# A fixed timetable for the modulation product, and loops written out, in a two-block transformer kernel

## The chip, the core and the metric

The kernel runs on one core of a Trainium2 chip. The metric is the device time of one execution in microseconds, as the median of three runs: 2840.77 us (2834.28 to 2845.24). Five engines take part, each with its own list of instructions that it works through in order: TensorE (PE, with its weight loads PEld), VectorE (DVE), ScalarE (ACT), GpSimd (POOL, idle here but for four small fills) and SyncE (SP), which only issues DMAs. They are tied together by semaphores alone: an instruction may wait until a semaphore has a value, and what stands behind it on its engine waits with it.

## What is computed

Two transformer blocks over 256 tokens of width 2048, all in float32. The first has a gated linear recurrence beside windowed attention and a feed-forward part with a squared ReLU; the second has differential attention beside indexed sparse attention and a gated feed-forward part. The second block's norms are modulated by a vector that is computed from an input `c`, independent of the tokens:

```python
def second_block(x, c, ..., w_ada, b_ada, ...):
    mod = jax.nn.silu(c) @ w_ada[l] + b_ada[l]          # (1, 2048) @ (2048, 12288)
    shift_a, scale_a, gate_a, shift_f, scale_f, gate_f = jnp.split(mod, 6, axis=-1)
    h = rms_norm(x, g_attn_pre[l]) * (1.0 + scale_a[:, None]) + shift_a[:, None]
    ...                                                  # attention, gate_a
    h = rms_norm(x, g_ffn_pre[l]) * (1.0 + scale_f[:, None]) + shift_f[:, None]
    ff = (jax.nn.silu(h @ w_gate[l]) * (h @ w_up[l])) @ w_down[l]
    x = x + gate_f[:, None] * rms_norm(ff, g_ffn_post[l])
```

The product with `w_ada` reads 96 MB of weights for one row of results. It is called the modulation product here.

## The kernel before

**The stream of panels.** Nearly all the time goes into products with large weights. A weight panel is 512 rows by 512 columns (1 MB). `load` on SP brings panel p into slot p mod 4 of `raw`; it waits on `wl_ready` until both halves of panel p-4 have been worked up. A panel is two halves of 128 x 1024. For each half, `feed` on ACT makes `wh`, the weights rounded to fp32r; `feed` on DVE makes `wl`, the rest (`raw - wh`); then `step` on PE runs 8 pairs of matmuls on it, one of 512 columns with `wh` (L436) and one of 256 with `wl` (L437). `wh` and `wl` have four slots of a half each, and `feed` runs four halves ahead of PE: in the loop over a step's halves, at half h, ACT and DVE prepare half h + 4, for which ACT waits until PE is done with half h (`half_used`). A step is four panels (eight halves; in one stage a step of four is followed by one of two, in the last one of three), and gives four tiles of 128 output features in PSUM. At a step's end ACT copies one part of each tile (`copy_halves`), DVE adds the other (`total`, L1274), and in the feed-forward layers both go on to make the next operand (L1741, L1745, L1157, L1750).

**The stages**, in order: L1 (11 steps, first input projection), recurrence and attention, LGY (8 double steps: gates and output projections), L4 (4 steps), LF1 (32 steps: four times four steps up, `w_up`, and four down, `w_down`), L7 (11 steps), second attention, L8 (4), LF2 (2 x 12 + 10 steps).

**The modulation product** runs beside this on DVE. It has 12 chunks of 1024 columns, and a chunk 16 adds: `ada_add(chunk, k)` adds 128 x 1024 weights times a value per partition to `ada_acc` (L1662, the first one L1659). Number the adds n = 16 chunk + k. Weights for add n lie in slot k mod 4 of a ring of four (`ada_w`, `ada_more`). `ada_load` on SP (L238) brings them in; it waits on `ada_used` until add n-4 is done, since that one used the same slot. After a chunk's last add, `ada_sums` on PE sums `ada_acc` over the partitions (8 matmuls of one column, L453) into a bank of PSUM, and `ada_close` on DVE reads that bank into `mod` (L1668). PE waits on `ada_read` for that before it begins the step that writes this bank again.

Where these stand before: chunk 0 in the last four double steps of LGY, chunks 1 to 8 in LF1 (one in each four steps), 9 in L7, 10 and 11 in LF2. In LF1 `ADA_HALVES` puts adds 0 to 3 at halves 0, 2, 5, 7 of a chunk's first step, and so on, and the last four at halves 0 to 3 of the fourth; the sums come after half 5 of the fourth step, their reading on DVE at half 7, behind the `feed` there. Each load of panel 4s + k in LF1 is followed on SP by the load for add 4s + k, which waits for the add of four places before.

**Loops.** L1, LGY, LF1, L7, L8 and LF2 use loops on the engines (`Fori`), each with a body of two to twelve steps: the register holds the round, and a branch leads back.

Of the kernel before, what the change touches and what calls it, by code (L numbers as in the profile page):

```python
# [78 lines left out]
ADA_HALVES = [{0: 0, 2: 1, 5: 2, 7: 3}, {0: 4, 2: 5, 5: 6, 7: 7}, {0: 8, 2: 9, 5: 10, 7: 11}, {0: 12, 1: 13, 2: 14, 3: 15}]  # L79
# [6 lines left out]
def build(nc, x, norm_mix, w_in, lb_logits, hg_norm, q_norm, k_norm, sinks, w_hg_out, w_at_out,  # L86
# [6 lines left out]
    with ctx:  # L93
# [24 lines left out]
        sq = at("sq", [P, 2, 4, T], F32, 184)  # L118
        ada_more1 = at("ada_more1", [P, 2, 1024], F32, 184)
        ada_more2 = at("ada_more2", [P, 2, 1024], F32, 156)  # L120
# [17 lines left out]
        ada_ring1 = [ada_w[:, 0, :], ada_w[:, 1, :], ada_more1[:, 0, :], ada_more1[:, 1, :]]  # L138
        ada_ring2 = [ada_w[:, 0, :], ada_w[:, 1, :], ada_more2[:, 0, :], ada_more2[:, 1, :]]
# [81 lines left out]
        def _(sp):  # L221
            slots = raw[:].rearrange("p s (k n) -> p s k n", k=KT_PANEL)

            def load(p, slot, parts):


                sp.wait_ge(wl_ready, 2 * p + 2)
                for n, (c0, width, src) in enumerate(parts):
                    inc = 16 if n < len(parts) - 1 else PANEL_INC - 16 * n
                    sp.dma_start(slots[:, slot, :, c0:c0 + width], src).then_inc(raw_loaded[slot], inc)  # L230

# [3 lines left out]
            def ada_load(chunk, k, ring):  # L235

                sp.wait_ge(ada_used, 16 * chunk + k + 1)
                sp.dma_start(ring[k % 4], w_ada_2[0, k * P:(k + 1) * P, bass.ds(1024 * chunk, 1024)]  # L238
                             ).then_inc(ada_loaded[k % 4], 16)
# [5 lines left out]
            with sp.Fori(0, 5) as i:  # L245
# [6 lines left out]
            for i in range(2):  # L252
                for s in range(4):
# [9 lines left out]
                    if (i, s) == (0, 3):  # L263
                        sp.wait_ge(sem("swa_out_lo"), 8)
                    if 3 <= 4 * i + s < 7:
                        for k in range(4):
                            ada_load(0, 4 * (4 * i + s - 3) + k, ada_ring1)
# [3 lines left out]
            def plain(lay, w, steps):  # L271

                with sp.Fori(0, steps // 2) as i:
# [6 lines left out]
            sp.wait_ge(sem("hs_lo"), 2 * ND)  # L280
            wup = kview(w_up)
            wdn = w_down[0].rearrange("(k p) n -> p k n", p=P)
            with sp.Fori(0, 4) as c:
                for s in range(4):
                    for k in range(4):
                        load(LF1.panel + 32 * c + 4 * s + k, k,
                             [(0, 512, ks(wup, k)[:, :, bass.ds(2048 * c + 512 * s, 512)])])
                        ada_load(2 * c + 1, 4 * s + k, ada_ring2)
                for s in range(4):
                    for k in range(4):  # L290
                        load(LF1.panel + 32 * c + 16 + 4 * s + k, k,
                             [(0, 512, wdn[:, bass.ds(16 * c + 4 * k, 4), 512 * s:512 * s + 512])])
                        ada_load(2 * c + 2, 4 * s + k, ada_ring2)
            for s in range(10):
                for k in range(4):
                    load(L7.panel + 4 * s + k, k, [(0, 512, ks(win2, k)[:, :, 512 * s:512 * s + 512])])
                    if (s, k) == (2, 0):
                        sp.wait_ge(sem("rooted"), 2)
                    if 2 <= s <= 5:
                        ada_load(9, 4 * (s - 2) + k, ada_ring1)  # L300
# [5 lines left out]
            with sp.Fori(0, 2) as c:  # L306
                for s in range(8):
                    for k in range(4):
# [3 lines left out]
                        if s and k < 2:  # L312
                            if (s, k) == (1, 0):
                                sp.wait_ge(sem("squares_read"), 4)
                            ada_load(c + 10, 2 * s - 2 + k, ada_ring1)
                for s in range(4):
                    for k in range(4):
                        load(LF2.panel + 48 * c + 32 + 4 * s + k, k,
                             [(0, 512, wd2[:, bass.ds(16 * c + 4 * k, 4), 512 * s:512 * s + 512])])
                        if s == 0 and k < 2:  # L320
                            ada_load(c + 10, 14 + k, ada_ring1)
# [29 lines left out]


# [62 lines left out]
        def _(pe):  # L415
            def step(p, dp, t, dt, tiles, rhs, panels=4, split=None, ada=None, ada_at=5, ada_before=None, between=None):
# [3 lines left out]
                if ada_before is not None:  # L420
                    pe.wait_ge(ada_read, ada_before)
                pe.wait_ge(tile_summed, 4 * (t + dt) + 4)
                last = len(tiles) - 1
                for h in range(2 * panels):
# [17 lines left out]
                    if ada is not None and h == ada_at:  # L442
                        ada_sums(ada, t + 1, dt)
# [21 lines left out]
            def norm_sums(k, t):  # L465

                if k in AT_ONCE:
                    for j in range(4):
                        pe.wait_ge(sem("squared"), 4 * k + j + 1)
                        for i in range(4):  # L470
                            mm = nc.tensor.matmul(ps[:, bank(t, 0), 0:T], ones[:], sq[:, j % 2, i, :],
                                                  start=(j == 0 and i == 0), stop=(j == 3 and i == 3))
                        mm.then_inc(sem("squares_read"), 1)
                else:
                    pe.wait_ge(tile_summed, 4 * t + 4)
                    pe.wait_ge(sem("squares_folded"), 2 * AHEAD.index(k) + 2)
                    for j in range(2):
                        if j:
                            pe.wait_ge(sem("squared"), 4 * k + 4)
                        for i in range(4):  # L480
                            mm = nc.tensor.matmul(ps[:, bank(t, 0), 0:T], ones[:], sq[:, j, i, :],  # L481
# [108 lines left out]
            with pe.Fori(1, 3) as i:  # L590
# [1382 lines left out]
```

## Time and profile before

| | |
|---|---|
| median of 3 runs | 2840.77 us |
| the profiled execution | 2840.2 us |
| its span, first to last instruction | 2838.4 us |
| PE busy | 2656.5 us (94%) |
| DVE busy | 1840.0 us (65%) |
| ACT busy | 1320.4 us (47%) |
| mean DMA rate | 197 GB/s |
| mean granted TensorE clock | 0.958 of full speed |

Busy times are of one engine and run beside each other. A busy PE counts from a matmul's start to its modelled end, and the ends overlap the next starts: a pair of L436 and L437 takes less than the sum of its two durations. The chain of the page follows the end of the execution back through what released what. The granted clock has two levels, 1 and 0.5 (2.4 and 1.2 GHz).

### The profile page before, as it was taken

To read this page: it belongs to the slowest core of one execution; us is meant where nothing else is said; L and a number is where in the kernel's file an instruction comes from. 1 tells how busy PE (TensorE), PEld (TensorE's weight loads), DVE (VectorE), ACT (ScalarE), POOL (GpSimd) and SP (SyncE) were. 2 spreads that over 40 slices of the span, in tenths; PEclk is the share of its full clock that TensorE was granted. 3 is DMA by queue.
4 is the path that set the end of the run, shared out by engine and by line. 5 is a ranking of instruction groups with operands and counts; after the bars stand their busy time and mean duration, and the time that the engine had idled before them with its cause. 6 is when DMAs were issued, how large, how long until landed. Compare 5 with 4: busy or idle time off the path is not lost.

```text
span 2838.4 us, 40209 instructions
## 1 busy us (share of the span) xinstructions
PE 2656.5 (94%) x14858; PEld 2292.6 (81%) x14858; DVE 1840.0 (65%) x2620; ACT 1320.4 (47%) x2027; POOL 0.2 (0%) x4
## 2 busy tenths in 40 slices
PE   7999779999999999999999999968899999999998
PEld 7888568888888888788888787747778888888887
DVE  5566455567686677677677675684566656665555
ACT  5455255445543344344344543354464435544444
POOL 0000000000000000000000000000000000000000
PEclk9999589999999999999999999989899999999999
DMA  7554015677676786677667484402366657765552
GB/s 251 196 188 155 0 51 187 202 230 253 210 262 244 254 288 231 235 256 272 241 243 273 171 285 155 159 1 100 123 203 228 219 172 239 239 209 178 187 191 89
DMA packets 329875, 558.45 MB, mean 197 GB/s; under 512 B 13526, under 2 KB 158128, under 8 KB 329176
## 3 DMA queue, kind: packets, MB, share of 16 engines
q1 hardware_dynamic: 326960, 552.26, 57.3%
q10 hardware_dynamic: 2728, 3.71, 0.4%
q8 instruction: 116, 1.90, 0.3%
q14 instruction: 71, 0.58, 0.1%
HBM read 551.72 MB, written 4.19 MB: 196 GB/s over the span
## 4 chain that ended last, share of the span: by engine, by line
PE 86%; DVE 7%; ACT 4%; issue 3%; DMA 1%; ACTq 0%; DVEq 0%; SPq 0%
PE ps L436 53%; PE ps L437 27%; ACT wh L830 1%; DVE ada_acc L1662 1%; DVE wl L1268 1%; PE ps L453 1%; PE ps L516 1%; DMA raw<-w_in 1%; PE ps L527 1%; DVE sm_cols L1383 1%; PE ps L727 1%; PE ps L504 0%; ACT ts L908 0%; PE ps L631 0%; PE ps L481 0%
## 5 line engine op out<-in xcount | busy, mean ns | idle before, releaser
L436 PE MATMUL ps<-hs,wh 128*128 128x512 f32 x4816 | 1707.0, 399 | 45.2 <-issue 18.6
L1268 DVE TENSOR_TENSOR wl<-raw,wh 128x1024 fp32r<-128x1024 f32 x856 | 1041.2, 1224 | 850.7 <-ACT wh L830 843.8
L830 ACT ACTIVATE wh<-raw 128x1024 fp32r<-128x1024 f32 x856 | 899.8, 1059 | 1223.1 <-PE ps L437 1204.2
L437 PE MATMUL ps<-hs,wl 128*128 128x256 f32 x4816 | 1355.2, 281 | 0.0
L436 PEld LDWEIGHTS ps<-hs,wh 128*128 128x128 f32 x4816 | 912.0, 189 | 266.3 <-issue 38.1
L437 PEld LDWEIGHTS ps<-hs,wl 128*128 128x128 f32 x4816 | 917.9, 191 | 1.2 <-issue 1.2
L436 PE MATMUL ps<-ff,wh 128*128 128x512 f32 x1728 | 612.0, 398 | 15.6 <-DVE mod L1668 15.6
L437 PE MATMUL ps<-ff,wl 128*128 128x256 f32 x1728 | 487.0, 282 | 0.0
L436 PEld LDWEIGHTS ps<-ff,wh 128*128 128x128 f32 x1728 | 327.0, 189 | 94.0 <-DVE wl L1268 14.7
L437 PEld LDWEIGHTS ps<-ff,wl 128*128 128x128 f32 x1728 | 329.4, 191 | 0.0
L842 ACT ACTIVATE te<-ps 128x256 f32<-128x256 f32 x445 | 132.6, 381 | 6.2 <-PE ps L437 6.2
L1274 DVE TENSOR_TENSOR ts<-ps,te 128x256 f32<-128x256 f32 x344 | 121.7, 416 | 6.8 <-ACT te L842 6.8
L1662 DVE SCALAR_TENSOR_TENSOR ada_acc<-ada_more,sm_cols,ada_acc 128x1024 f32<-128x1024 f32 x96 | 122.8, 1280 | 0.0
L1662 DVE SCALAR_TENSOR_TENSOR ada_acc<-ada_w,sm_cols,ada_acc 128x1024 f32<-128x1024 f32 x84 | 107.5, 1280 | 0.0
L527 PE MATMUL ps<-ident,smw 128*128 128x128 f32 x96 | 19.1, 370 | 38.0 <-DVE smw L1415 15.1
L1157 ACT ACTIVATE ff<-ts 128x256 fp32r<-128x256 f32 x64 | 22.8, 418 | 66.1 <-DVE ts L1745 66.1
L527 PEld LDWEIGHTS ps<-ident,smw 128*128 128x128 f32 x96 | 15.8, 193 | 41.4 <-DVE smw L1423 22.6
L938 ACT ACTIVATE smw<-smw,sm_cols 128x128 f32<-128x128 f32 x80 | 35.2, 441 | 26.4 <-DVE sm_cols L1392 26.4
L436 PE MATMUL ps<-ohg,wh 128*128 128x512 f32 x128 | 46.5, 398 | 0.0
L436 PE MATMUL ps<-oat,wh 128*128 128x512 f32 x128 | 46.5, 398 | 0.0
L1274 DVE TENSOR_TENSOR z<-ps,te 128x256 f32<-128x256 f32 (+2 forms) x101 | 35.7, 417 | 2.4 <-ACT te L842 2.4
L437 PE MATMUL ps<-ohg,wl 128*128 128x256 f32 x128 | 35.8, 280 | 0.0
(235 smaller groups left out, 1329.6 us busy)
## 6 DMA issues: line engine op xcount, KB each, us to landing
raw<-w_down SPq DMA_DIRECT2D x108, 1024.0 KB
raw<-w_in SPq DMA_DIRECT2D x80, 1024.0 KB
raw<-w_up SPq DMA_DIRECT2D x64, 1024.0 KB
ada_w<-w_ada SPq DMA_DIRECT2D x96, 512.0 KB, 4.6
ada_more<-w_ada SPq DMA_DIRECT2D x96, 512.0 KB, 4.1
raw<-w_gate SPq DMA_DIRECT2D x88, 512.0 KB
raw<-w_up SPq DMA_DIRECT2D x88, 512.0 KB
raw<-w_in SPq DMA_DIRECT2D x68, 512.0 KB
```

The source lines that it names most:

```text
L436: nc.tensor.matmul(ps[0:m, b, :], wh[:, slot, w0:w0 + m], x2, start=k == 0, stop=False)
L437: mm = nc.tensor.matmul(ps[0:m, b, 0:T], wl[:, slot, w0:w0 + m], x2[:, 0:T], start=False, stop=end)
L453: mm = nc.tensor.matmul(ps[:, bank(t, 0), j:j + 1], ada_acc[:, j * P:(j + 1) * P], ones[:, 0:1], start=True, stop=True)
L516: mm = nc.tensor.matmul(ps[:, m, QT[qt]], v["q"](g, m, qt), v["k"](g, m)[:, 0:KEYS[qt]], start=True, stop=True)
L527: mm = nc.tensor.transpose(ps[:, 4 + o, i * P:(i + 1) * P], src[:, i * P:(i + 1) * P], ident[:])
L727: nc.tensor.matmul(ps[:, b, 0:n * T], rot[:, w, :], z[:, t0:t0 + n, :].rearrange("p a t -> p (a t)"), start=True, stop=True).then_inc(sem( ...
L830: nc.scalar.activation(wh[:, h % WH_SLOTS, :], raw[:, slot, HALF * q:HALF * (q + 1)], ACT.Copy).then_inc(wh_ready, 1)
L842: nc.scalar.activation(te[0:m, n, :], ps[0:m, bank(t, n), T:2 * T], ACT.Copy).then_inc(half_copied, 1 if n < 3 and n < last else 4 - n)
L938: nc.scalar.activation(p, p, ACT.Exp, bias=nmx[:, g % 2, i:i + 1], accum_out=su[:, g % 2, i:i + 1]).then_inc(s["expd"], 1)
L1268: nc.vector.tensor_tensor(wl[:, h % WH_SLOTS, :], raw[:, slot, HALF * q:HALF * (q + 1)], wh[:, h % WH_SLOTS, :], ALU.subtract).then_inc(wl ...
L1274: nc.vector.tensor_tensor(dst, ps[0:m, bank(t, n), 0:T], te[0:m, n, :], ALU.add).then_inc(tile_summed, inc)
L1662: ins = nc.vector.scalar_tensor_tensor(out=ada_acc[:], in0=ring[k % 4], scalar=csil[:, k:k + 1], in1=ada_acc[:], op0=ALU.mult, op1=ALU.add)
```

## The change

Three things change.

1. All loops on the engines become Python loops, so each instruction stands once in the program, and waits and addresses are constants.
2. The modulation product gets a table of its own. Its 12 chunks lie in 48 steps: the last four double steps of LGY, the four of L4, the 32 of LF1 and steps 1 to 8 of LF2 (none in L7 any more). A chunk's adds stand at half 6 of the step before its first (add 0), at halves 0, 2, 4, 6 of its first three steps (adds 1 to 12), at half 7 of the third and at halves 0 and 1 of the fourth (13 to 15). `feed` on DVE looks up in `ADA_ADDED` whether an add follows it. The sums come after half 3 of the fourth step on PE, their reading at half 5 on DVE. PE's wait for the reading stays at the start of the next step.
3. The loads for the adds are issued by `load` itself: the load for add n+4 stands behind that of panel (half of add n + 4) // 2, from `ADA_LOADED`. Its wait is as before, until add n is done. Half h of panel p has the number 2p + h there, and add n stands behind the `feed` of the half four further on.

With it, `ada_more` has one place in memory, and `sq` gets two (`sq_first`, `sq_last`), by `squares_of`.

```diff
-ADA_HALVES = [{0: 0, 2: 1, 5: 2, 7: 3}, {0: 4, 2: 5, 5: 6, 7: 7}, {0: 8, 2: 9, 5: 10, 7: 11}, {0: 12, 1: 13, 2: 14, 3: 15}]
+ADA_STEPS = ([LGY.panel + 6 * s for s in range(4, 8)] + [L4.panel + 4 * s for s in range(4)]
+             + [LF1.panel + 4 * s for s in range(32)] + [LF2.panel + 4 * s for s in range(1, 9)])
+ADA_PLACES = [(-1, 6)] + [(s, h) for s in range(3) for h in (0, 2, 4, 6)] + [(2, 7), (3, 0), (3, 1)]
+ADA_SUMS, ADA_CLOSES = 3, 5
+def ada_half(chunk, step, h):
+    first = ADA_STEPS[4 * chunk] if step < 0 else ADA_STEPS[4 * chunk + step]
+    if step < 0:
+        first -= 6 if chunk == 0 else 4
+    return 2 * first + h
+ADA_ADDED = {ada_half(m, *ADA_PLACES[k]): 16 * m + k for m in range(12) for k in range(16)}
+ADA_LAST = LF2.panel + 5
+ADA_LOADED = {ADA_LAST: [160, 161, 162, 163]}
+for at_half, n in ADA_ADDED.items():
+    if n + 4 < 160 or 164 <= n + 4 < 192:
+        ADA_LOADED.setdefault((at_half + 4) // 2, []).append(n + 4)
+ADA_SUMMED = {ada_half(m, 3, ADA_SUMS): m for m in range(12)}
+ADA_CLOSED = {ada_half(m, 3, ADA_CLOSES): m for m in range(12)}
+ADA_BEFORE = {ADA_STEPS[4 * m + 3] + 4: m for m in range(12)}
@@ SP: load, at its end
+                for n in ADA_LOADED.get(p, []):
+                    ada_load(n)
@@ SP: ada_load
-                sp.wait_ge(ada_used, 16 * chunk + k + 1)
+                sp.wait_ge(ada_used, n + 1)
@@ SP: LF1 (the other stages likewise)
-            with sp.Fori(0, 4) as c:
+            for c in range(0, 4):
                 for s in range(4):
                     for k in range(4):
                         load(LF1.panel + 32 * c + 4 * s + k, k,
                              [(0, 512, ks(wup, k)[:, :, bass.ds(2048 * c + 512 * s, 512)])])
-                        ada_load(2 * c + 1, 4 * s + k, ada_ring2)
@@ PE: step
-                if ada_before is not None:
-                    pe.wait_ge(ada_read, ada_before)
                 pe.wait_ge(tile_summed, 4 * (t + dt) + 4)
+                if p + dp in ADA_BEFORE:
+                    pe.wait_ge(ada_read, ADA_BEFORE[p + dp] + 1)
...
-                    if ada is not None and h == ada_at:
-                        ada_sums(ada, t + 1, dt)
+                    if 2 * (p + dp) + h in ADA_SUMMED:
+                        ada_sums(ADA_SUMMED[2 * (p + dp) + h], t + 1, dt)
@@ DVE: feed, at its end
+                at_half = h + 2 * dp - 4
+                if at_half in ADA_ADDED:
+                    ada_add(ADA_ADDED[at_half] // 16, ADA_ADDED[at_half] % 16)
+                if at_half in ADA_CLOSED:
+                    ada_close(ADA_CLOSED[at_half])
```

On DVE, in LF1, the end of a chunk's third step and its fourth step (up) before. `wl` is a `feed`, `ada_acc` an add, `mod` the reading of the sums:

```order
L1268 TENSOR_TENSOR wl<-raw,wh 128x1024 [waits wh_ready] x2
L1662 SCALAR_TENSOR_TENSOR ada_acc<-ada_more_68,sm_cols,ada_acc 128x1024 [waits ada_used,ada_loaded3]
L1274 TENSOR_TENSOR ts<-ps,te 128x256 [waits half_copied] x4
...
L1268 TENSOR_TENSOR wl<-raw,wh 128x1024 [waits wh_ready]
L1662 SCALAR_TENSOR_TENSOR ada_acc<-ada_w,sm_cols,ada_acc 128x1024 [waits ada_used,ada_loaded0]
...
L1662 SCALAR_TENSOR_TENSOR ada_acc<-ada_more_68,sm_cols,ada_acc 128x1024 [waits ada_used,ada_loaded3]
L1268 TENSOR_TENSOR wl<-raw,wh 128x1024 [waits wh_ready] x4
L1668 TENSOR_TENSOR mod<-ps,cols 128x8 [waits ada_summed]
L1274 TENSOR_TENSOR ts<-ps,te 128x256 [waits half_copied] x4
```

The same place of the changed kernel:

```order
L1282 TENSOR_TENSOR wl<-raw,wh 128x1024 [waits wh_ready]
L1298 SCALAR_TENSOR_TENSOR ada_acc<-ada_w,sm_cols,ada_acc 128x1024 [waits ada_used,ada_loaded1]
L1310 TENSOR_TENSOR ts<-ps,te 128x256 [waits half_copied] x4
...
L1298 SCALAR_TENSOR_TENSOR ada_acc<-ada_more,sm_cols,ada_acc 128x1024 [waits ada_used,ada_loaded2]
L1282 TENSOR_TENSOR wl<-raw,wh 128x1024 [waits wh_ready]
L1298 SCALAR_TENSOR_TENSOR ada_acc<-ada_more,sm_cols,ada_acc 128x1024 [waits ada_used,ada_loaded3]
L1282 TENSOR_TENSOR wl<-raw,wh 128x1024 [waits wh_ready] x4
L1304 TENSOR_TENSOR mod<-ps,cols 128x8 [waits ada_summed]
L1282 TENSOR_TENSOR wl<-raw,wh 128x1024 [waits wh_ready]
L1295 TENSOR_SCALAR ada_acc<-ada_w,sm_cols 128x1024 [waits ada_summed,ada_loaded0]
```

Two of the four adds of the fourth step have gone, the reading stands two halves earlier, and the next chunk's first add follows before the step is over.

On SP, in LF1, the turn from `w_up` to `w_down` before. A `raw` row is a panel, an `ada` row the load for one add; the rows named ISA and REGISTER_ALU are the loop's registers and waits:

```order
L230 DMA raw<-w_up 128x4x512
L237 REGISTER_ALU
L238 ISA [waits ada_used]
L238 DMA ada_more_68<-w_ada 128x1024
L227 ISA
L230 ISA [waits wl_ready]
L230 DMA raw<-w_down 128x4x512
L237 ISA
L238 ISA [waits ada_used]
L238 DMA ada_w<-w_ada 128x1024
```

And of the changed kernel, which has a chunk's end there:

```order
L255 DMA raw<-w_up 128x4x512 [waits wl_ready]
L268 DMA ada_w<-w_ada 128x1024 [waits ada_used] x2
L255 DMA raw<-w_up 128x4x512 [waits wl_ready]
L268 DMA ada_more<-w_ada 128x1024 [waits ada_used] x2
L255 DMA raw<-w_up 128x4x512 [waits wl_ready]
L255 DMA raw<-w_down 128x4x512 [waits wl_ready] x2
L268 DMA ada_w<-w_ada 128x1024 [waits ada_used]
L255 DMA raw<-w_down 128x4x512 [waits wl_ready]
```

The two kinds of loads still alternate, with two pairs at a chunk's end. What is not in these rows is which add a load waits for: that is set by the number n in `ada_load` and by the panel behind which it stands.

## Rows read from the trace of the kernel before

**Rows 1.** Page, part 4: the chain that ended last, share by engine.
```profile
PE 86%; DVE 7%; ACT 4%; issue 3%; DMA 1%; ACTq 0%; DVEq 0%; SPq 0%
```
**Rows 2.** Waits of PE: line, waited for, us in total, times, longest.
```profile
PE ps L436 <- issue: 18.6, 4, 6.2
PE ps L436 <- DVE mod L1668: 18.1, 7, 2.7
PE ps L453 <- DVE ada_acc L1662: 6.8, 4, 1.9
```
**Rows 3.** Timeline, end of a chunk in LF1: start, us, instruction, [idle before].
```profile
1062.79 0.28 PE L437 MATMUL ps<-hs,wl 128*128 128x256 f32 x1
...
1065.33 0.16 DVE L1668 TENSOR_TENSOR mod<-ps,cols 128x8 f32 x1
...
1065.74 0.49 PE L436 MATMUL ps<-ff,wh 128*128 128x512 f32 x1 [2.67 <-DVE mod L1668]
```
**Rows 4.** Timeline, end of a chunk that is a loop's end too.
```profile
1164.40 0.79 PE L436 MATMUL ps<-hs,wh 128*128 128x512 f32 x1 [6.18 <-issue]
```
**Rows 5.** Timelines of SP and PE, LGY, 540 to 575 us.
```profile
554.26 5.98 SPq L238 DMA_DIRECT2D ada_more<-w_ada  x2
560.28 8.00 SPq L230 DMA_DIRECT2D raw<-w_in  x8
...
568.93 0.47 PE L436 MATMUL ps<-hs,wh 128*128 128x512 f32 x1 [1.30 <-DVE wl L1268]
```
**Rows 6.** Chain of waits, same place: start, us, what.
```profile
558.60 1.29 DVE ada_acc L1662
...
559.91 0.33 SPq L238
...
560.76 5.69 DMA raw<-w_in
...
566.47 1.07 ACT wh L830
...
567.56 1.24 DVE wl L1268
```
**Rows 7.** Timelines of DVE and SP, LF1, an add, its loads, and a step's end.
```profile
985.15 1.28 DVE L1662 SCALAR_TENSOR_TENSOR ada_acc<-ada_more,sm_cols,ada_acc 128x1024 f32<-128x1024 f32 x1
...
992.01 1.41 DVE L1274 TENSOR_TENSOR ts<-ps,te 128x256 f32<-128x256 f32 x4
...
997.53 1.23 DVE L1268 TENSOR_TENSOR wl<-raw,wh 128x1024 fp32r<-128x1024 f32 x1
998.68 1.28 DVE L1662 SCALAR_TENSOR_TENSOR ada_acc<-ada_w,sm_cols,ada_acc 128x1024 f32<-128x1024 f32 x1
...
986.59 0.35 SPq L238 DMA_DIRECT2D ada_more<-w_ada  x1
987.23 0.39 SPq L230 DMA_DIRECT2D raw<-w_up  x1
```
**Rows 8.** Busy time by windows, LF1; last columns granted clock, DMA share, GB/s.
```profile
991.50:992.50 1.00, 1.00 (x8) 0.86 (x7) 1.00 (x3) 0.00 (x0) 0.00 (x0) 1.00 0.72 277
992.50:993.50 1.00, 1.00 (x7) 0.91 (x6) 1.00 (x4) 0.00 (x0) 0.00 (x0) 1.00 0.55 57
```
**Rows 9.** The same for LGY, for L4 with LF1, and LF2's steps 1 to 8.
```profile
396.50:675.00 278.50, 272.44 (x1542) 236.19 (x1543) 168.71 (x222) 134.20 (x200) 0.00 (x0) 0.99 0.66 212
675.00:1558.60 883.60, 851.20 (x4764) 742.31 (x4762) 649.78 (x874) 380.72 (x530) 0.00 (x0) 0.97 0.71 249
...
2085.60:2268.50 182.90, 182.90 (x1037) 158.69 (x1036) 118.88 (x146) 89.60 (x130) 0.00 (x0) 1.00 0.68 227
```
**Rows 10.** Timeline of PE, LGY: a chunk's sums, all 16 matmuls as one row.
```profile
669.43 1.84 PE L453 MATMUL ps<-ones,ada_acc 128*128 128x1 f32 x16
```
**Rows 11.** Two windows of LF1 at either clock.
```profile
1056.00:1059.00 3.00, 3.00 (x11) 2.53 (x10) 0.00 (x0) 0.00 (x0) 0.00 (x0) 0.50 1.05 393
1076.00:1079.00 3.00, 3.00 (x19) 2.67 (x18) 1.97 (x2) 1.29 (x2) 0.00 (x0) 1.00 1.02 387
```

More of the change, by code:

```diff
@@ L76 @@
 WH_SLOTS = 4
-ADA_HALVES = [{0: 0, 2: 1, 5: 2, 7: 3}, {0: 4, 2: 5, 5: 6, 7: 7}, {0: 8, 2: 9, 5: 10, 7: 11}, {0: 12, 1: 13, 2: 14, 3: 15}]
+ADA_STEPS = ([LGY.panel + 6 * s for s in range(4, 8)] + [L4.panel + 4 * s for s in range(4)]
[16 more added lines that the diff above has]
+ADA_BEFORE = {ADA_STEPS[4 * m + 3] + 4: m for m in range(12)}
+ADA_BANKS = ([LGY.step + 15, L4.step + 4] + [LF1.step + 4 * m + 4 for m in range(8)]
+             + [LF2.step + 5, LF2.step + 9])
 RAW_SLOTS = 4
@@ L243, in _ @@
             sp.wait_ge(vectors_loaded, 16 * N_VECTORS)
-            with sp.Fori(0, 5) as i:
+            for i in range(0, 5):
                 for s in range(2):
@@ L271, in plain @@
             def plain(lay, w, steps):
-                with sp.Fori(0, steps // 2) as i:
+                for i in range(0, steps // 2):
                     for s in range(2):
@@ L305, in _ @@
             wd2 = w_down_2[0].rearrange("(k p) n -> p k n", p=P)
-            with sp.Fori(0, 2) as c:
+            for c in range(0, 2):
                 for s in range(8):
@@ L589, in _ @@
                 step(4 * s, 0, s, 0, FULL, from_hs, split=(sem("hs_lo"), 0) if s == 0 else None)
-            with pe.Fori(1, 3) as i:
+            for i in range(1, 3):
                 for s in range(2):
@@ L783, in _ @@
             attention(DSA, first=diff_norms)
-            with pe.Fori(0, 2) as i:
+            for i in range(0, 2):
                 for s in range(2):
@@ L795, in _ @@
             ff2_lo = sem("ff2_lo")
-            with pe.Fori(0, 2) as c:
+            for c in range(0, 2):
                 for s in range(8):
@@ L1041, in two_steps @@
                     copy_halves(t, 2 * i, p + 4, 8 * i)
-            with act.Fori(1, 3) as i:
+            for i in range(1, 3):
                 two_steps(L1, i)
@@ L1135, in mixed_high @@
                     nc.scalar.activation(hs[:, j, 0:T], z[:, Z_MIX + j, :], ACT.Copy).then_inc(sem("hs_hi"), 1)
-            with act.Fori(0, 2) as i:
+            for i in range(0, 2):
                 for s in range(2):
@@ L1168, in _ @@
             down(0)
-            with act.Fori(1, 3) as c:
+            for c in range(1, 3):
                 hidden(c)
@@ L1175, in _ @@
             hs_high(FILL_A, shift=norms[NORM_A][3])
-            with act.Fori(0, 3) as i:
+            for i in range(0, 3):
                 two_steps(L7, i)
@@ L1541, in two_steps @@
                     finish(i, s, t)
-            with dve.Fori(1, 3) as i:
+            for i in range(1, 3):
                 two_steps(L1, i, to_z)
@@ L1701, in mixed_low @@
                                             ).then_inc(sem("hs_lo"), 1)
-            with dve.Fori(0, 2) as i:
+            for i in range(0, 2):
                 for s in range(2):
@@ L1757, in _ @@
             ffn_steps(0, range(8), first=True)
-            with dve.Fori(1, 3) as c:
+            for c in range(1, 3):
                 ffn_steps(c, range(8))
@@ L1893, in accumulate @@
                     nc.vector.tensor_tensor(y, y, ts[:, n, :], ALU.add).then_inc(sem("ff_added"), 1)
-            with dve.Fori(0, 2) as c:
+            for c in range(0, 2):
                 for s in range(12):
```

125 lines of the change are left out of this document (47 added, 78 removed).

## The prediction

> **What bounds the kernel now.** I read the chain of waits first: PE holds 86% of it, DVE and ACT 11% together [rows 1]. So PE sets the time and the others count only where PE waits for them. The waits of PE come next: 18.1 us for the reading of the modulation sums (`mod`), 18.6 us of "issue" in four stretches, 6.8 us for a last add before its sums [rows 2]. The timeline shows what the first is: PE ends a chunk's last half, and the reading stands on DVE behind the `feed` that needs just that half, so PE idles 2.67 us before the next step [rows 3]. Where a round of LF1's loop ends at the same place the gap is 6.18 us [rows 4], 3.5 us more.
>
> SP's queue decides what the change brings. SP issues panels and add loads in one order; a load that waits holds all that follow. One stretch in LGY shows what that does: SP waits until 559.91 to issue loads for adds, then sends eight panel halves in a burst, and PE has a gap of 1.30 us [rows 5]. The chain there runs add, SP, DMA, ACT, DVE, PE: add at 558.60, load of the add 559.91, panel issued behind it, landed 566.45, `wh` from 566.47, `wl` from 567.56 [rows 6]. In the kernel before this closes only now and then, because the load in question waits for an add that was done long ago.
>
> **The waits that go.** The reading moves from half 7 to half 5. PE still has two halves to run (182.9 us for 64 halves in LF2 [rows 9], 2.86 us each, so 5.7 us), and the reading is there about 2.5 us after half 5. Ten waits of 2.5 to 2.8 us go (26 us), and a later one (at LF1's end) is followed by a norm anyway. The loops' back edges: 3.5 us at two rounds of LF1 [rows 3, 4], about 1 us at LF2, none seen elsewhere: 8 us. The low clock after such gaps (0.50 against 1.00, 11 against 19 matmuls in 3 us [rows 11]) would save some 15 us more. Alone, this would give 2840.2 - 26 - 8 - 15 = 2791 us. Code fetch rests on the row first: the branch costs 3.5 us where PE had stopped for the reading before it. The Trainium skill (Runtime: NRT & Kernel Launch, Instruction fetch mechanics) says a taken branch outside the two pages held forces a fetch. By that rule alone all seven rounds would cost it; the trace shows it in three.
>
> **The wait that is put in its place.** This is the large term. Add n stands behind the `feed` of half A + 4, A its half; the load for add n+4 stands on SP behind panel (A + 4)/2 = p, whose first half that very `feed` works up. It waits for add n. So panel p+1 is issued only after DVE has worked up the first half of panel p and done an add. SP used to run three panels ahead there; now it is at most one. In the order before, the load behind panel p waited for an add behind the `feed` of half 2p - 4, about four halves (11 us) earlier, and that is what covered the DMA. Behind the waiting load on SP stand all panels, and PE waits for these within two halves.
>
> The loop per panel, from add to next add: the add 1.28 us, 0.16 to SP (985.15 + 1.28 to 986.59) [rows 7]; DMA of 0.5 MB and of the panel's 1 MB behind it; ACT 1.06 and DVE 1.15 (wl from 997.53, add from 998.68 [rows 7]), with 0.06 between them. The DMA: issued 986.59, and traffic ends in the window from 992.5, at 57 GB/s of some 390, so near 992.65, 6.1 us [rows 8]; in LGY from 559.91 to 566.45, 6.5 us, where a panel has two issues [rows 6]. I take 6.2 and 6.5: the loop is P = 1.28 + 0.16 + 6.2 + 1.06 + 1.15 + 0.06 = 9.9 us per panel, 10.1 with two issues (558.60 to 567.56 + 1.15 directly [rows 6]). PE needs 5.7 us for a panel: it becomes the one that waits, some 4 us per panel. The work of DVE at a step's end (992.01 to 997.53, 5.5 us [rows 7]) lies in the DMA's shadow of 7.4 us less one `feed` of 1.15, so costs nothing; without that cover up to 2 us at each of 16 steps.
>
> What bears on the DMA part in the Trainium skill (DMA: Bandwidth & Descriptors, Anatomy of one DMA) is that DMA engines wait on no semaphore, the wait is on the issuing sequencer; the burst in [rows 5] agrees. The page's fit, 2.0 us plus bytes over 436 GB/s, would give 5.6 us for the 1.57 MB, P = 9.3 and some 3355 us; the trace's 6.1 and 6.5 decide against it.
>
> Per chunk of 16 panels: adds 0 to 12 are 12 loops. 12 to 13 is one `feed` and add more, 1.15 + 1.19 = 2.3 us. 13 to 14 is a loop, 14 to 15 again 2.3. From add 15 to the next add 0 panel 15 must come (add, DMA, ACT, DVE: 10.2 us until PE starts its first half), PE run that half (2.9), and ACT and DVE follow (2.2): 15.2, since panels 16 and 17 are not held. Sum: 13 P + 19.8 = 148.5 us at P = 9.9.
>
> - L4 and LF1, chunks 1 to 9: 9 x 148.5 = 1337 us against 883.6 [rows 9]: +453.
> - LF2 steps 1 to 8, chunks 10 and 11, P = 10.1: 2 x 151.5 = 303 against 182.9 [rows 9]: +120.
> - LGY, chunk 0: a double step has six panels and four adds, three loops and one such end, 3 x 10.1 + 15.4 = 45.7 against 34.3: +11.4, twice; the third with one add more +13.7; less the gaps of before like that of [rows 5], 4: +32. That LGY as a whole took 278.5 us [rows 9] is the frame for it.
> - Outside these: the reading's wait in L7 and two in LF2 (7.8), three sums of 1.84 [rows 10] that now lie in the chunks counted, a back edge of LF2: -14. The waits inside L4, LF1 and their back edges are in the 883.6.
> - Clock: before its sums PE waits for add 15. Half 26 starts with add 12, half 27 ends at 5.9, add 15 at 2.3 + 9.9 + 2.3 + 1.3 = 15.8: 10 us idle. After gaps of this kind the clock was at its low level (0.50 [rows 11]). The sums and two halves (7.6 us, from 1.5 us after add 15's start) have 1.1 us of cover before panel 15 comes; one or two low stretches of 3.4 us lose 1.4 to 3: 0.3 to 2 us a chunk, 13 us in all. Between the panels a low clock costs nothing as long as the 5.7 us stay below 9.9.
>
> Sum: 453 + 120 + 32 - 14 + 13 = +604, on 2840.2 us of the profiled execution (0.6 under the median, so the same): 3445 us. The other parts cost nothing: `ada_more` and `sq` only lie elsewhere, constants in place of registers shorten what the sequencers do beside PE, and the same instructions run on PE and DVE.
>
> **Rivals.**
> - *The slots cover it; faster.* If SP found the adds done when it comes to them, only the waits above would go: 2791 us, plus about 5 for last adds that come one us later before the sums: 2796. It decides by whether add n is done before the `feed` of half 2p - 5, at which panel p+1 could go. For it: four slots of `raw`. Against it: by its place the add comes five halves later than that, and [rows 6] shows the loop closed.
> - *Late once a step.* As in LGY before, where the held loads cost one gap of 1.30 us and then came in a burst [rows 5]: 48 steps of 1.3 to 2 us on 2796, about 2875. Against it: there the loads that were held stood in a block behind a double step; now each panel has one.
> - *The clock stays low.* With 4 us of idleness in 9.9, PE may be granted 1.2 GHz throughout; 19 against 11 matmuls [rows 11] makes a panel 9.9 to 10.3 us, the gaps vanish, and the sums and ends, where PE is on the path, stretch: a chunk near 166, 12 x 17 on top: 3650. Against it: once PE is busy without gaps, it came back to 1.00 by 1076 [rows 11].
>
> **Chances.** My forecast 0.88, late once a step 0.04, clock low 0.05, cover 0.03. The forecast's range: P from 9.4 to 10.3 over some 153 loops is -77 to +61 us; the clock -9 to +11; step ends out of cover up to +30: 3365 to 3540 us, and as it holds more than 8 in 10 it is the range given. Within 0.5% (14 us) is what a measurement of this kernel can hardly tell from no change. Faster has the cover case, 0.03; slower the other three, 0.96; same 0.01 from their edges.
>
> **What the profile after would show.** Right: PE's waits led by `wl` (L1282), 2 to 4 us each, well over a hundred of them, behind ACT waiting for DMA of `raw`; 12 waits of 8 to 10 us at the sums; none or almost none for `mod`; panels in LF1 about 9.9 us apart on SP, each issued right behind an add's load, and a chunk's readings 148 us apart; "issue" without its 6.2 us stretches; PE busy about 80%, mean clock below 0.9. Wrong: SP issuing panels two or more ahead; readings under 110 us apart; or a panel loop of 9.9 us with PE busy all through at the low clock. The size is wrong if the DMA part of the loop lands outside 5.7 to 6.6 us.

## The result

| | before | after |
|---|---|---|
| median | 2837.53 us (2830.2 to 2845.24, 4 runs) | 3545.87 us (3539.7 to 3555.21, 4 runs) |
| profiled execution | 2840.2 us | 3543.9 us |
| its span | 2838.4 us | 3542.1 us |
| PE busy | 2656.5 us (94%) | 2884.5 us (81%) |
| mean granted clock | 0.958 | 0.889 |

The ratio is 1.2495, with a 95% interval of 1.2468 to 1.2522. The change makes the kernel a quarter slower. The prediction was 3445 us with a range of 3365 to 3540: the direction and the mechanism were right, the size was 100 us short, and the time lies just outside the range.

### The profile page after: what moved, and what is told of

It reads as the page before. It is cut to its first block, busy times and chain, and to the rows that moved or that the text cites. A ratio compares the mean times of both kernels' runs of the same rounds, so it can differ in the third digit from the quotient of the medians.

```text
span 3542.1 us, 36689 instructions
## 1 busy us (share of the span) xinstructions
PE 2884.5 (81%) x14858; PEld 2455.1 (69%) x14858; DVE 1834.1 (52%) x2620; ACT 1297.3 (37%) x2021; POOL 0.2 (0%) x4
## 4 chain that ended last, share of the span: by engine, by line
PE 43%; DMA 28%; DVE 12%; ACT 7%; issue 7%; SPq 2%; ACTq 0%; DVEq 0%
PE ps L455 25%; DMA raw<-w_up 13%; PE ps L456 13%; DMA raw<-w_down 9%; DVE ada_acc L1298 6%; ACT wh L844 5%; DMA raw<-w_out 3%; DMA raw<-w_in 1%; SPq L268 1%; DVE wl L1282 1%; DMA raw<-w_at_out 1%; PE ps L472 1%; SPq L255 1%; PE ps L535 1%; PE ps L523 0%
## 5 line engine op out<-in xcount | busy, mean ns | idle before, releaser
L455 PE MATMUL ps<-hs,wh 128*128 128x512 f32 x4816 | 1829.4, 420 | 280.6 <-DVE wl L1282 255.9
L456 PE MATMUL ps<-hs,wl 128*128 128x256 f32 x4816 | 1406.1, 292 | 0.0
L455 PEld LDWEIGHTS ps<-hs,wh 128*128 128x128 f32 x4816 | 967.8, 201 | 544.1 <-DVE wl L1282 185.1
L456 PEld LDWEIGHTS ps<-hs,wl 128*128 128x128 f32 x4816 | 973.9, 202 | 1.2 <-issue 1.2
L455 PE MATMUL ps<-ff,wh 128*128 128x512 f32 x1728 | 677.5, 430 | 145.5 <-DVE wl L1282 145.5
L455 PEld LDWEIGHTS ps<-ff,wh 128*128 128x128 f32 x1728 | 358.9, 208 | 244.3 <-DVE wl L1282 97.0
L456 PE MATMUL ps<-ff,wl 128*128 128x256 f32 x1728 | 514.0, 297 | 0.0
L456 PEld LDWEIGHTS ps<-ff,wl 128*128 128x128 f32 x1728 | 361.1, 209 | 0.0
L472 PE MATMUL ps<-ones,ada_acc 128*128 128x1 f32 x192 | 39.9, 338 | 91.2 <-DVE ada_acc L1298 91.2
L472 PEld LDWEIGHTS ps<-ones,ada_acc 128*128 128x128 f32 x192 | 39.3, 312 | 94.4 <-issue 94.4
L455 PE MATMUL ps<-ohg,wh 128*128 128x512 f32 x128 | 51.1, 429 | 22.2 <-DVE wl L1282 22.2
L546 PE MATMUL ps<-ident,smw 128*128 128x128 f32 x96 | 18.9, 367 | 39.6 <-DVE smw L1452 16.2
L455 PEld LDWEIGHTS ps<-ohg,wh 128*128 128x128 f32 x128 | 26.3, 205 | 30.3 <-issue 15.4
```

The lines of the kernel that those rows point to most:

```text
L455: nc.tensor.matmul(ps[0:m, b, :], wh[:, slot, w0:w0 + m], x2, start=k == 0, stop=False)
L456: mm = nc.tensor.matmul(ps[0:m, b, 0:T], wl[:, slot, w0:w0 + m], x2[:, 0:T], start=False, stop=end)
L472: mm = nc.tensor.matmul(ps[:, bank(t, 0), j:j + 1], ada_acc[:, j * P:(j + 1) * P], ones[:, 0:1], start=True, stop=True)
L546: mm = nc.tensor.transpose(ps[:, 4 + o, i * P:(i + 1) * P], src[:, i * P:(i + 1) * P], ident[:])
```

## The profile after

The page, part 1, and the first row of part 4, the chain that ended last (compare [rows 1]):

```profile
PE 2884.5 (81%) x14858; PEld 2455.1 (69%) x14858; DVE 1834.1 (52%) x2620; ACT 1297.3 (37%) x2021; POOL 0.2 (0%) x4
...
PE 43%; DMA 28%; DVE 12%; ACT 7%; issue 7%; SPq 2%; ACTq 0%; DVEq 0%
```

PE holds 43% of the chain where it held 86%. DMA has come from 1% to 28%. DVE's and ACT's busy times are about what they were (1834 and 1297 us for 1840 and 1320), so they do no more work: they stand in a chain now. PE runs the same matmuls and is busy 228 us longer, with the mean granted clock at 0.889 in place of 0.958. The waits of PE (answering to [rows 2]):

```profile
PE ps L455 <- DVE wl L1282: 423.5, 136, 7.6
PE ps L472 <- DVE ada_acc L1298: 91.2, 11, 11.9
...
PE ps L455 <- issue: 7.9, 3, 5.2
```

PE waits 136 times for `wl`, 3.1 us each in the mean, and eleven times for a chunk's last add, 8.3 us in the mean. For the reading of the sums (`mod`) it waits no more, and the "issue" of 18.6 us is down to 7.9. What the change was to remove is removed; the waits for `wl` and for last adds have come to 515 us, from 14 before. They lie where the modulation product runs. The busy time by windows for LGY's last four double steps, L4 with LF1, and LF2's steps 1 to 8 (columns as in [rows 8]):

```profile
536.30:729.80 193.50, 154.35 (x786) 131.52 (x785) 94.85 (x126) 65.80 (x105) 0.00 (x0) 0.89 0.55 179
729.80:2141.00 1411.20, 1021.24 (x4778) 862.67 (x4776) 667.13 (x895) 371.43 (x535) 0.00 (x0) 0.84 0.48 162
2664.80:2985.50 320.70, 230.43 (x1058) 194.53 (x1058) 134.95 (x162) 86.25 (x129) 0.00 (x0) 0.83 0.51 159
```

L4 with LF1 took 883.6 us [rows 9]; it now takes 1411.2, with its DMA share down from 0.71 to 0.48: the DMA engines are idle half the time, though PE waits for what they bring.

The loop can be read off the chain of waits in LF1, about one panel (start, us, what):

```profile
1111.07 1.29 DVE ada_acc L1298
1112.36 0.02 issue
1112.37 0.34 SPq L268
...
1112.76 6.03 DMA raw<-w_down
...
1118.81 1.07 ACT wh L844
...
1119.90 0.04 DVE wl L1282
1119.94 1.11 issue
1121.04 1.28 DVE ada_acc L1298
```

and off SP's timeline at the same place:

```profile
1112.37 0.34 SPq L268 DMA_DIRECT2D ada_more<-w_ada  x1
1112.76 0.45 SPq L255 DMA_DIRECT2D raw<-w_down  x1
1122.35 0.34 SPq L268 DMA_DIRECT2D ada_more<-w_ada  x1
1122.74 0.99 SPq L255 DMA_DIRECT2D raw<-w_down  x1
```

An add ends at 1112.36, SP issues the load that waited for it at 1112.37 and the panel at 1112.76; the panel lands at 1118.79, ACT and DVE work its first half up, and the next add starts at 1121.04, 9.97 us after the first one. (The row 1119.94 "issue" is the rest of `wl`, 1.15 us in all.) In [rows 6] this chain stood at one place in LGY; now it closes once for nearly every panel. Between 1112.76 and 1122.35 SP issues nothing.

## The experiments

**Three panels of lead.** The loads for the adds stand behind a panel three later on SP, and all else is as in the changed kernel. If the closed loop is the cause, this opens it.

```diff
-        ADA_LOADED.setdefault((at_half + 4) // 2, []).append(n + 4)
+        ADA_LOADED.setdefault((at_half + 4) // 2 + 3, []).append(n + 4)
```

> One number of the changed kernel is altered: the load for add n+4 stands behind the panel three further on, (half of add n + 4) // 2 + 3, so SP asks for the add about one half after it comes by instead of seven. The theory (panels are held on SP behind a load that waits for an add) expects the whole loss to go and the waits for the reading and the back edges to stay gone: about 2795 us, no waits of 2 to 4 us for wl in a row, sums waited for by less than 3 us. A rival says that the loss comes from the timetable's own work: the adds at every second half and the sums after half 3 keep DVE and PE late; then the time stays above 3400 us.

Measured: 2796.63 us (2789.51 to 2806.47), ratio to before 0.9859 (0.9816 to 0.9902). One number in the table of loads is worth 749 us. A repetition gave 2789.24 us (2787.18 to 2800.72), ratio 0.9847 (0.9821 to 0.9873). ACT's timeline in LF1 shows the loop open:

```profile
1015.84 1.06 ACT L844 ACTIVATE wh<-raw 128x1024 fp32r<-128x1024 f32 x1 [1.65 <-PE ps L456]
```

ACT waits for PE to give back a slot of `wh`, no longer for a panel. PE waits for `wl` once, 0.3 us. The adds stand at the same halves of DVE as in the changed kernel, so their new places are not what costs.

**One panel of lead.** The same line with `+ 1`. It asks how much lead is needed.

> As the run with three panels, but only one panel of lead: (half of add n + 4) // 2 + 1. The loop from add to SP to DMA to ACT to DVE and back then spans two panels of 5.7 us of PE work, and at 10.3 us it fits in 11.4 us, so the theory expects nearly all of the loss to go: 2795 to 2850 us, with small waits at steps' ends and where a fetch of code falls in. If the loss were proportional to the panels of lead missing (a third of it back per panel), it would be near 3300 us.

Measured: 2835.21 us (2828.67 to 2845.33), ratio 0.9993 (0.9973 to 1.0012). With one panel the loop runs over two panels and PE's 5.7 us a panel cover it nearly everywhere: the waits for `wl` are three, 2.3 us in all. Late adds before the sums cost 32.3 us in all, where three panels of lead leave 13.1; that is 19 of the 39 us between the two medians, and the rest I cannot place. The first row is of this kernel, the second of the one with three:

```profile
PE ps L472 <- DVE ada_acc L1298: 32.3, 11, 5.6
```

```profile
PE ps L472 <- DVE ada_acc L1298: 13.1, 7, 2.8
```

**The loops written out, alone.** The kernel before with its 18 loops as Python loops, nothing else.

```diff
-            with sp.Fori(0, 4) as c:
+            for c in range(0, 4):
```

> The kernel before with its loops written out and nothing else changed. From its trace the two back edges of LF1 cost 3.5 us each and that of LF2 0.9; with the low clock that followed the two long gaps (one stretch of 3.4 us more than after the short gaps) about 8 to 11 us go: 2827 to 2830 us. The gaps of 2.5 to 2.8 us for the reading stay, ten of them and the one before the norm. A rival: code now has to be fetched anew for each round and the fetches compete with the panels; then no gain or a loss.

Measured: 2829.89 us (2814.29 to 2837.79), ratio 0.9966 (0.9944 to 0.9989). Its waits:

```profile
PE ps L436 <- DVE mod L1668: 24.8, 10, 2.5
...
PE ps L436 <- issue: 12.3, 3, 5.3
```

The reading costs ten waits of 2.5 us with or without loops; in the kernel before seven were put down to `mod` [rows 2], two lay in stretches of 6.2 us put down to issue, and one was put down to L1274. The gap of 6.18 us of [rows 4] is 2.48 us here, so a back edge cost 3.7 us where PE had stopped before it, as predicted (3.5). The unrolling has no part in the loss; by itself it gains 10 us. It does not bring more code pages either. The page, part 3, the queue that carries PE's code, first before, then the changed kernel (packets, MB, share):

```profile
q8 instruction: 116, 1.90, 0.3%
```

```profile
q8 instruction: 117, 1.92, 0.2%
```

From the kernel with its loops written out to three panels of lead it is another 33 us by the medians. In the profiles PE's idle time (span less busy) falls from 175 to 148 and 151 us, as the reading's ten waits go. The time at the low clock, summed over the trace with idle time included, does not clearly change: 222 us, then 228 and 214.

**The panel ahead of the held load.** SP still waits for the add, but issues the panel first and the 0.5 MB for the add behind it.

```diff
+                held = ADA_LOADED.get(p - 1, [])
...
+                if held:
+                    sp.wait_ge(ada_used, held[-1] + 1)
                 sp.wait_ge(wl_ready, 2 * p + 2)
...                                   # the panel's DMA
-                for n in ADA_LOADED.get(p, []):
+                for n in held:
                     ada_load(n)
```

> The changed kernel with the same holding of panels (panel p+1 is issued only when add n is done), but the panel's 1 MB goes out before the add's 0.5 MB instead of behind it. In the loop this leaves out one issue (0.39 us) and the transfer of 0.5 MB (1.35 us at 390 GB/s): 1.75 us less in each of some 153 loops and 24 chunk ends' DMA. The theory that the loop is the bound expects 250 to 300 us less than the changed kernel, 3250 to 3300 us, if PE at its low clock does not hold it up, and not under 3200. If it were the count of waits on SP or DVE's work that costs, it would stay within 20 us of 3546.

Measured: 3320.46 us (3314.69 to 3325.51), ratio 1.1709 (1.1668 to 1.175), 225 us less than the changed kernel. SP's timeline and a piece of the chain:

```profile
1010.77 0.39 SPq L263 DMA_DIRECT2D raw<-w_down  x1
1011.20 0.49 SPq L274 DMA_DIRECT2D ada_w<-w_ada  x1
```

```profile
1010.77 5.30 DMA raw<-w_down
```

The panel lands 5.30 us after its issue; with the add's load in front of it, it was 6.42 from the first issue (1112.37 to 1118.79). The mean loop fell from 10.28 to 8.91 us in L4 and LF1, by 1.37, and from 10.59 to 8.60 in LF2, by 2.0; over 117 and 26 loops that is 160 + 52 = 212 of the 225 us. The expectation was 1.75 a loop and 250 to 300 us. The issue of the add's load is out of the loop altogether: the panel goes out 0.03 us after the add, where it was 0.42. The transfer of 0.5 MB is out of it only in part: it starts 0.43 us behind the panel's issue and runs beside it, and of the 1.37 us only 0.98 are left for it, against 1.35 expected. A chunk's end stays at 17.3 to 18.0 us in chunks 2 to 8. Of the 749 us that three panels of lead give back, three tenths thus go with the order alone, while the wait stands, and the rest only with the wait.

**Another place for the code pages.** In the changed kernel some panels land about 2 us later than the others. One of them is the panel issued at 1080.42. The DMA view of the panel before it (1070 to 1077) and of this one (1080 to 1089):

```profile
DMA packets 672, 1.57 MB, mean 225 GB/s; under 512 B 32, under 2 KB 32, under 8 KB 672
...
q1 hardware_dynamic: 672, 1.57, 65.0%
```

```profile
DMA packets 673, 1.59 MB, mean 177 GB/s; under 512 B 32, under 2 KB 32, under 8 KB 672
...
q1 hardware_dynamic: 672, 1.57, 55.0%
q8 instruction: 1, 0.02, 0.7%
```

The same 672 packets, and one more of 16 KB on the queue "instruction": a page of code, 256 instructions of PE, which is one step of a stage. What it does to the rate (windows of 1 us of both panels, last columns granted clock, DMA share, GB/s):

```profile
1073.00:1074.00 1.00, 1.00 (x7) 0.87 (x6) 0.00 (x0) 0.00 (x0) 0.00 (x0) 1.00 1.03 401
...
1084.00:1085.00 1.00, 1.00 (x8) 0.88 (x7) 0.00 (x0) 0.00 (x0) 0.00 (x0) 1.00 1.01 258
...
1086.00:1087.00 1.00, 0.30 (x2) 0.00 (x0) 0.00 (x0) 0.00 (x0) 0.00 (x0) 1.00 0.40 154
1087.00:1088.00 1.00, 0.00 (x0) 0.00 (x0) 0.00 (x0) 0.00 (x0) 0.00 (x0) 1.00 0.39 152
```

About 400 GB/s become 258 and then 152, with 0.39 of the DMA engines busy. By the semaphore's updates in the trace ten of the panel's sixteen shares were in by 1086.54, and the last six came between 1088.30 and 1088.91: a few DMA engines finish late while the rest have nothing left. To tell whether the code page is the cause or only stands near, this kernel has 32 transposes more at its very start (each call of `x_turns` makes two), with their weight loads 64 instructions on PE (0.25 of a page), so that every later page boundary falls earlier in the work by a quarter of a step.

```diff
+                if t == 0:
+                    for b in (0, 1, 2, 3, 4, 5, 6, 0, 1, 2, 3, 4, 5, 6, 0, 1):
+                        x_turns(xin, t, b)
```

> The changed kernel with 32 more transposes on PE at the very start (64 instructions, one panel's worth; their output is written again by the same transposes). In the changed kernel's trace, panels land 6.3 to 6.7 us after the issue of the add's load in front, but 8.1 to 9.0 us when a 16 KB packet of the queue that carries PE's code starts within 0.6 us of the panel's issue: in chunk 3 behind adds 3, 7 and 11. A page is 256 instructions, 128 matmuls with their weight loads, so one step. If the fetch of code is the cause, the slow panels move with the pages: the late ones of chunk 3 are then behind adds 2, 6 and 10 (one panel earlier) or, where the fetch falls between two transfers, vanish, and no longer behind 3, 7 and 11. If it is the place of the panel in HBM or in the stage, they stay behind 3, 7 and 11. The total stays near 3546 us, within 1%.

Measured, one execution: 3550.8 us against 3543.9. The slow panels moved. The chain's DMA pieces in the same chunk, first of the changed kernel (panels behind adds 3, 5, 6 and 7), then of this one (behind adds 2, 3, 6, 7 and 10):

```profile
1080.42 8.49 DMA raw<-w_down
...
1102.89 5.92 DMA raw<-w_down
...
1112.76 6.03 DMA raw<-w_down
...
1122.74 8.32 DMA raw<-w_down
```

```profile
1070.00 7.19 DMA raw<-w_down
...
1081.14 6.01 DMA raw<-w_down
...
1111.07 8.08 DMA raw<-w_down
...
1123.10 6.08 DMA raw<-w_down
...
1152.73 8.73 DMA raw<-w_down
```

In the changed kernel the panels behind adds 3, 7 and 11 are slow; here 3 and 7 are normal (1081.14, 1123.10) and those behind adds 6 and 10 are slow, the one behind add 2 by about half as much. That is one panel earlier, as expected. Over chunks 1 to 9 of the changed kernel, from the issue of the add's load to the panel's landing: of 12 loops a chunk, 16 had such a packet start between 0.7 us before and 0.3 us behind the panel's issue and took 8.22 us in the mean; the other 92 took 6.53. With the boundaries moved, 15 took 8.43 and 93 took 6.60. So the slow panels go with the code pages, 1.7 us each in the mean; single ones vary, from 6.4 to 9.0 us with a page beside them and from 6.2 to 7.8 without. Why some DMA engines fall so far behind for 16 KB the trace does not tell. Nor does a page cost that much in every order: with the panel ahead of the held load, the same count gives 5.61 us from the panel's issue to its landing in 16 loops with a page and 5.31 in the 92 others. Part of what that order gains is thus the pages' cost.

**One of eight sums.** At a chunk's end PE stands idle for the last add, and its clock is low after that. The windows of the changed kernel about one end, the idle time, the sums with a half behind them, and what follows:

```profile
1029.00:1032.00 3.00, 0.00 (x0) 0.00 (x0) 2.88 (x3) 0.00 (x0) 0.00 (x0) 0.50 0.47 122
1032.00:1038.30 6.30, 6.27 (x25) 5.91 (x26) 0.00 (x0) 0.00 (x0) 0.00 (x0) 0.50 0.90 294
1038.30:1045.50 7.20, 7.20 (x43) 6.29 (x42) 4.21 (x4) 4.06 (x5) 0.00 (x0) 0.99 0.73 275
```

and the timeline from the last add to the next chunk's first (start, us, instruction, idle before):

```profile
1030.61 1.27 DVE L1298 SCALAR_TENSOR_TENSOR ada_acc<-ada_more,sm_cols,ada_acc 128x1024 f32<-128x1024 f32 x1
...
1032.03 3.55 PE L472 MATMUL ps<-ones,ada_acc 128*128 128x1 f32 x16 [7.80 <-DVE ada_acc L1298]
...
1039.78 2.01 ACT L844 ACTIVATE wh<-raw 128x1024 fp32r<-128x1024 f32 x2 [11.73 <-DMA raw<-w_up]
...
1045.46 1.06 ACT L844 ACTIVATE wh<-raw 128x1024 fp32r<-128x1024 f32 x1 [0.89 <-PE ps L456]
...
1047.70 0.75 DVE L1295 TENSOR_SCALAR ada_acc<-ada_w,sm_cols 128x1024 f32<-128x1024 f32 x1
```

From 1030.61 to 1047.70 it is 17.1 us, where I had predicted 15.2. PE is busy without a gap from 1032.03; ACT at 1045.46 waits for PE and not for a panel. The sums take 3.55 us, against 1.84 at the high clock [rows 10]. To price PE's part, seven of the eight groups' sums are left out (that part of the modulation vector isn't computed):

```diff
-                for j in range(8):
+                for j in range(1):
```

> The changed kernel with one matmul of the sums' eight (left out: the sums of seven of eight groups of 128 modulation values). In the changed kernel the sums take 3.55 us, at the low clock, after the longest wait of a chunk. My prediction had 0.3 to 2 us per chunk for the low clock there on PE's path; chunks ends came out 2.3 us longer than predicted. If PE's late sums are on the path, a chunk's end (add 15 to the next add 0, 17.1 to 18.1 us in chunks 2 to 8) gets 1.5 to 3 us shorter; if the end is set by panel 15, which waits behind two loads for adds, it stays within 0.5 us, and the total near 3546 us.

Measured, one execution: 3541.1 us, inside the changed kernel's own 3539.7 to 3555.21. In chunks 3 to 8 the ends are 16.0 to 16.7 us instead of 17.3 to 18.1, each 0.8 to 2.1 us less, 1.4 in the mean. In chunks 1 and 2 they are longer, 22.1 and 18.4 us instead of 20.8 and 17.1, and why is open. The sums take 0.6 us instead of 3.55, so some 3 us were taken out of PE's work and about half of that came back. In these six ends PE, once it has run the sums and two halves, waits again for `wl`, 0.5 to 1.7 us, where it was busy without a gap before. So PE at the low clock ends last in the changed kernel, but panel 15, issued behind two loads for adds, follows within 1 to 2 us and then takes over.

**The best version.** With three panels of lead PE still waits 13.1 us for last adds, and the clock falls after some of those waits. The sums go one half later, behind half 4, and their reading to half 6.

```diff
-ADA_SUMS, ADA_CLOSES = 3, 5
+ADA_SUMS, ADA_CLOSES = 4, 6
...
+        ADA_LOADED.setdefault((at_half + 4) // 2 + 3, []).append(n + 4)
```

> The version with three panels of lead, and the sums after half 4 and their reading at half 6 in place of 3 and 5. With three panels of lead PE still waits 2.6 to 2.8 us before the sums of the four chunks that end in a step up, each with a low clock of 3.4 to 10 us after it, and 0.6 to 0.8 us in others. One half more is 2.86 us, so these waits should go; the reading at half 6 comes 2.5 us after PE's half 6, just inside half 7. Expected: 12 us of waits and 5 to 12 us of low clock less, 2775 to 2782 us. If the reading then ends last, gaps of up to 1 us would come back before the next step.

Measured: 2773.57 us (2763.11 to 2776.35), ratio 0.9769 (0.9746 to 0.9792). The expectation was 2775 to 2782 us; the kernel with the sums behind half 3 had 2789.24 beside it. PE waits no more for `ada_acc`; the time at the low clock, idle time included, fell to 183 us in all (228 and 214 with the sums behind half 3, 240 before, 787 in the changed kernel). But ten small gaps put down to "issue" remained. Timeline of DVE and PE at one:

```profile
1045.10 0.16 DVE L1304 TENSOR_TENSOR mod<-ps,cols 128x8 f32<-128x8 f32 x1
...
1045.36 0.47 PE L455 MATMUL ps<-ff,wh 128*128 128x512 f32 x1 [0.48 <-issue]
```

PE starts 0.10 us after the reading ends: this looks like the wait for the reading again, shown as "issue". The last version reads behind half 5 (`ADA_SUMS, ADA_CLOSES = 4, 5`), and the version above ran once more beside it.

> Three panels of lead and the sums behind half 4, as in the version of 2773.57 us, but the reading behind half 5's feed instead of half 6's. In that version the profile has ten gaps of 0.43 to 0.48 us before a step that follows the sums, put down to issue, and each time the reading of the sums on VectorE ends 0.1 us before TensorE starts (reading 1045.10 to 1045.26, TensorE 1045.36). Theory that these gaps are the wait for the reading: it now comes a half earlier, 2.8 us, the ten gaps go, 4.5 us less, 2769 us (2763 to 2775), and issue falls from 11 gaps to 1 or 2. Rival, that the gaps are TensorE's own (the turn to another PSUM bank or a page of code): they stay at 0.45 us and the time stays at 2773.6. Second rival: half 5's reading meets the sums too early on VectorE and holds the feed of half 10 by some tenths of a microsecond; no gain either, with VectorE waiting for PSUM before L1304.

Measured: 2766.27 us (2761.81 to 2778.63), ratio 0.9748 (0.9721 to 0.9775); the other beside it 2773.11 us, ratio 0.9761 (0.9735 to 0.9788). PE's waits for "issue", first of the new one, then of the other:

```profile
PE ps L455 <- issue: 7.0, 2, 5.2
```

```profile
PE ps L455 <- issue: 11.1, 11, 5.2
```

The gaps were the reading: they are gone, 4.1 us. The times differ in the expected direction, but the two intervals overlap, so that these 4 us are shown in the profile and not in the time. Either version beats both kernels.

## Why the prediction was right in its mechanism and short in its size

- *The waits that go*: right. No wait for `mod`, no "issue" of 6.2 us. Three panels of lead isolate this part: 2789 and 2797 us in two sets of runs, 48 and 44 less than the kernel before beside them, where the rival "the slots cover it" had 2796. How much of that is the clock's term of 15 us no run separates. PE has six back edges in its loops and not seven (L1, LGY, L8 and LF2 one each, LF1 two); the sum does not use the number.
- *The wait put in its place*: right. SP issues nothing between a panel and the next add; 136 waits for `wl`, 3.1 us each (predicted: well over a hundred of 2 to 4); the lead alone turns it off.
- *The stages*, from a stage's first matmul to the next one's: L4 with LF1 +529 us (895.4 to 1424.8; predicted +453), LF2's steps 1 to 8 +140 (+120), LGY +50 (+32), outside these -15 (-14). The clock's +13 of the prediction lies inside the first three. That makes +704 against +604.
- *The failed step: the size of P.* The prediction took 6.2 us for the DMA of one loop and 9.9 for P, from two places of the trace of before. The mean P is 10.28 in LF1 and L4 and 10.59 in LF2. (Each holds one loop that no load holds, the last of chunk 9 with 5.00 us and of chunk 11 with 5.84; without these it is 10.32 and 10.78.) Without a page of code the DMA part is 6.53 us (+0.33), while SP's answer to the add is 0.03 and not 0.16 us (-0.13), with a constant in the wait in place of a register. With one, in 16 of 108, it is 8.22, which adds 0.25 us to the mean: (8.22 - 6.53) x 16/108. This is no term of the prediction: it took code fetch only at the loops' back edges, as something that goes. But the kernel before brings as many pages (116 against 117), about one a step, and there the lead of SP's panels hid them. Both places from which 6.2 and 6.5 us were read have no page near: the trace of before has them at 545.6 and 573.0, and at 984.0 and 1008.6. Over 117 loops in L4 and LF1 the 0.37 us make 43 us, over 26 in LF2 0.49 x 26 = 13. The 8.2 us, and the mean of all 108 loops, 6.78, lie outside the 5.7 to 6.6 that the prediction named as its test of size.
- *The failed step: the chunk's end.* 15.2 us were predicted from panel 15's chain, with the low clock as a separate 0.3 to 2 us. It was 17.1 to 18.1 in chunks 2 to 8 and 20.8 in chunk 1. The prediction let the sums and two halves lie beside panel 15 with 1.1 us of cover; PE in fact ran them at 0.50 and ended last, in chunks 3 to 8 0.8 to 2.1 us after panel 15's chain, which was itself late behind a second load. Of the 76 us missing in L4 and LF1 some 25 lie here, and about 8 I cannot place. In LF2 chunk 10's end (17.87) has 3 of the remaining 7 us of 20. In LGY most of the 18 lie at the ends too, which are 18.9 to 19.6 us where the prediction had 15.4; its nine loops, at 10.65 for 10.1, have 5.
- *The work at a step's end* cost nothing, as predicted: DVE's part hides in the DMA. *The clock stays low*, as a rival, was wrong: 0.84 in L4 with LF1, and PE waits.
- *The range*: its upper end came from P up to 10.3 and step ends. P was there at its edge and the chunk ends, which had only the clock's 11 us, on top of it. The parts named add up to 3359 and 3547 us, and the range given was 3365 to 3540. That the time of 3545.87 lies so close to it is partly luck: the 30 us for step ends, which cost nothing, stand in for the chunk ends, which were left out.

The Trainium skill (Runtime: NRT & Kernel Launch, Instruction fetch mechanics) holds that crossing into the next 16 KB of straight-line code is mostly hidden. For the instructions the trace agrees: in the 1411.2 us of L4 and LF1 a single stop of PE, 0.8 us, is put down to issue. For the panel that PE waits for it was not hidden once the loop had closed: 1.7 us, 16 times in L4 and LF1.

The fit in the Trainium skill (DMA: Bandwidth & Descriptors, Anatomy of one DMA) that the prediction set beside its sum is given there for one DMA issued by GpSimd, while a loop here has two, issued by SyncE. As an estimate by its figures 1.57 MB would take 5.6 us; 6.53 was measured. Nothing in the sum rests on it.

## What to carry to other kernels

When a DMA issue waits on an in-order queue, ask for every transfer behind it when it could have gone, and count how many are in flight once the wait closes: here a wait for an add that is at most one panel away cost 749 us, and three panels more of distance made it free. Moving work on one engine moves the loads that refill its buffers only if their place in the queue is given by the same table; check that the wait's event lies as far back as before. Once a loop over several engines is closed, everything in it is paid at full price, code pages and queue order included, so the price of one round must be measured in that state and not from a round that had slack.

## What was not expected of the hardware

- A page of code (16 KB, one packet) that starts with a 1.5 MB burst made the burst end 1.7 us later in the mean (8.22 against 6.53 us, 16 and 92 loops), the rate going from about 400 to 150 GB/s at its end; with the 1 MB panel in front of the 0.5 MB it was 0.3 us for the panel (5.61 against 5.31). With three panels of lead it costs nothing that PE's waits show (one wait for `wl`, 0.3 us).
- An issue of SP that waits on a constant started 0.03 us after the add that released it, and the next issue 0.39 us behind it; with a register in the wait these were 0.16 and 0.64 us [rows 7].
- "Issue" in the list of waits can be a semaphore all the same: ten gaps of 0.43 to 0.48 us, so named, went with an earlier reading.
- Left open: undisturbed steps of the feed-forward layers take either 22.2 or 22.6 us (four times 5.55 or 5.65 between adds two halves apart), within one kernel, and none of these runs tells why. The kernel with three panels of lead and its code pages elsewhere was not tried.
